# A second home for a seventh expert unit, in the columns of constants

### What is the reference?

```python
def hier_moe(hn, w_grp, w_exp, w_gate, w_up, w_down):
    ...
    g_logits = (xf @ w_grp).astype(jnp.float32)
    grp = jnp.argmax(g_logits, axis=-1).astype(jnp.int32)          # one group of 8 for each token
    ...
    top_p, top_i = lax.top_k(jax.nn.softmax(e_in, axis=-1), TOP_K_IN_GROUP)   # 2 of its 8 experts
    ...
    def expert_block(args):
        xb, e = args
        hh = jax.nn.silu(xb @ w_gate[e]) * (xb @ w_up[e])
        return hh @ w_down[e]

def first_block(...):
    ...
    for i in range(DEPTH):                                         # DEPTH = 2, 272 tokens, width 1024
        if i < N_A_LAYERS:
            h = h + short_conv_mixer(...)
        else:
            h = h + mla_mixer(...)                                 # latent attention
        h = h + hier_moe(...)                                      # 64 experts of width 256
    return rmsnorm(h, final_norm_g)[:, N_META:]

def reference(...):
    x = first_block(...)
    return second_block(x, ...)                                    # two layers: linear and sparse attention
```

### Which lines change?

`TWICE` goes from 7 to 6, so that unit 6 has two slots too. Its second slot is 2048 columns of the tile of constants, from `reset` to before `sinn`. These columns hold the scan's resets, the level masks (`lev`) and the tables `cosm`, `sinm`, `rotm` and `cosn`. They are no longer loaded at the beginning. Unit 6 of the second quad is loaded there ahead of each expert stage (`load_borrowed`), and the constants are loaded behind each stage (`give_back`). TensorE and VectorE wait for them at their next use, and three additions of masks move from the first expert stage to the start of the second block. The hunks left out change the count of `late_in` in two more waits.

```diff
@@ -38,7 +38,7 @@
 SLOT = 32
 ROUNDS = -(-T // SLOT)
 QU = 12
-TWICE = 7
+TWICE = 6
 MLA_SCALE = 192.0 ** -0.5
 NSA_SCALE = 128.0 ** -0.5
 MASKED = -1e30
@@ -289,10 +289,15 @@
 
         second_slots = arena[:, 0:4 * UNIT].rearrange("p (s n) -> p s n", n=UNIT)
 
+        borrowed = CONST_AT["reset"][0]
+        assert borrowed + UNIT <= CONST_AT["sinn"][0]
+
         def expert_slot(u, odd=False):
 
+            if odd and u == TWICE:
+                return consts[:, borrowed:borrowed + UNIT]
             if odd and u >= TWICE:
-                return x2_flat[:, 0:UNIT] if u == 10 else second_slots[:, 3 if u == 11 else u - TWICE, :]
+                return x2_flat[:, 0:UNIT] if u == 10 else second_slots[:, 3 if u == 11 else u - TWICE - 1, :]
             if u < RING:
                 return ring[:, u, :]
             return more_slots[:, u - RING, :] if u < QU - 1 else at_flat[:, :]
@@ -420,11 +425,21 @@
                         sp.wait_ge(*use)
                     sp.dma_start(expert_slot(u), experts[layer, 0, u]).then_inc(moe_sem[layer][f"landed{u}"], 16)
 
+            def load_borrowed(layer):
+
+                sp.wait_ge(moe_sem[layer][f"landed{TWICE}"], 16)
+                sp.dma_start(expert_slot(TWICE, True), experts[layer, 1, TWICE]).then_inc(moe_sem[layer][f"landed{TWICE}"], 16)
+
+            def give_back(use):
+
+                sp.wait_ge(*use)
+                sp.dma_start(expert_slot(TWICE, True), consts_in[:, borrowed:borrowed + UNIT]).then_inc(const_in, 16)
+
             def load_experts(layer):
                 m = moe_sem[layer]
                 experts_first(layer, [u for slot in (1, 2, 0) for u in (slot, PAIRS_OF_SLOTS + slot)])
                 sp.wait_ge(pr_done, 8 * layer + 8)
-                for u in range(TWICE, QU):
+                for u in range(TWICE + 1, QU):
                     if u == 10:
                         sp.wait_ge(route["lg_done"], layer + 1)
                     if u == 11:
@@ -467,27 +482,35 @@
                         free[u] = use
                     else:
                         free_more[u - RING] = use
+                return m["used"], last * (2 * QU) + (3 * QU + TWICE + 1)
 
             load_dense(*[(cv_pe, 2 * u + 2) for u in range(PAIRS_OF_SLOTS)])
-            sp.dma_start(consts[:, first_c:], consts_in[:, first_c:CONST_N]).then_inc(late_in, 16)
+            for at, end in ((first_c, borrowed), (borrowed + UNIT, CONST_N)):
+                sp.dma_start(consts[:, at:end], consts_in[:, at:end]).then_inc(late_in, 16)
             sp.dma_start(whole_small, consts_in[:, CONST_N:]).then_inc(late_in, 16)
             sp.dma_start(vecs[:, first_v:], vecs_in[:, first_v:]).then_inc(late_in, 16)
             for u in range(PAIRS_OF_SLOTS, 12):
                 load_dense((cv_pe, 2 * u + 2))
                 if u < PAIRS_OF_SLOTS + QU - RING:
                     experts_first(0, [RING + u - PAIRS_OF_SLOTS])
+            load_borrowed(0)
             load_dense(*[(pr_done, 2 * u + 2) for u in range(4)])
-            load_experts(0)
+            back = load_experts(0)
             load_dense(*[(ml["a_done"], u + 1) for u in range(3)])
+            give_back(back)
             experts_first(1, range(RING, QU))
             load_dense(*[(ml["pj_done"], n) for n in (8, 14, 18, 23, 26)])
+            sp.wait_ge(ml["q_ready"], 2)
+            load_borrowed(1)
             load_dense(*[(pr_done, 8 + 2 * u + 2) for u in range(4)])
-            load_experts(1)
+            back = load_experts(1)
             for layer in range(2):
                 for what, n in MAKES:
                     made = (b2["pj_done"], LAYER_TILES * layer + MADE[what, n])
                     if what in ("unit", "c1"):
                         load_dense(made)
+                    if layer == 0 and (what, n) == FIRST[PAIRS_OF_SLOTS - 1]:
+                        give_back(back)
                 load_dense(*[(b2["wo_done"], 16 * layer + 2 * u + 2) for u in range(8)])
             for c in range(0, DC, 2):
                 sp.wait_ge(b2["x_new"], 2 * DC + c + 2)
@@ -596,7 +619,7 @@
             def residual(layer, src, begin):
 
                 if layer == 0:
-                    t.next(late_in, 48)
+                    t.next(late_in, 64)
                     t.next(small_set, 4)
                     begin(0, range(7))
                     begin(1, range(7))
@@ -756,6 +779,7 @@
                         m = mm3(psum[:, 4 + c, 0:T], both(w, k, slice(c * P, c * P + P)), both(ml_qs, k, every), k, 8)
                 m.then_inc(ml["a_done"], 1)
                 t.next(ml["a_copied"])
+                t.next(const_in, 16)
                 mm(psum[:, 6, 0:T], C("rotm"), ml_kr, 0, 1).then_inc(ml["krot_done"], 1)
                 n_out = 0
 
...
@@ -1760,10 +1784,6 @@
                 tt(one, one, two, ALU.add)
                 tt(one, one, rep(pg, 8), ALU.mult)
                 over_groups(mo_w, one)
-                if layer == 0:
-                    lev = C("lev").rearrange("p (j t) -> p j t", j=7)
-                    for x in (lev[:, 4, :], lev[:, 5, :], C("ident")):
-                        tt(lev[:, MASK_OF[NEAR], :], lev[:, MASK_OF[NEAR], :], x, ALU.add)
                 if layer == 0:
                     for n in ("sinn", "sinc"):
                         ts(C(n)[0:16, :], C(n)[0:16, :], -1.0, ALU.mult)
@@ -1924,6 +1945,10 @@
                     carried()
                     lower_units(at + 3)
                     bounds()
+                    t.next(const_in, 16)
+                    lev = C("lev").rearrange("p (j t) -> p j t", j=7)
+                    for x in (lev[:, 4, :], lev[:, 5, :], C("ident")):
+                        tt(lev[:, MASK_OF[NEAR], :], lev[:, MASK_OF[NEAR], :], x, ALU.add)
                 lower_units(at + 5)
                 t.next(b2["sig_done"])
                 tt(b_g, b_g, rep(b_lbi[:, layer], SEQ), ALU.mult)
```

### Where does the old version spend its time?

One profiled execution on the slowest core, in us unless ns is written; L12 is line 12 of the kernel. 1 busy time (PEld: TensorE's weight loads), 2 busy tenths in 40 slices (PEclk: granted clock), 3 DMA queues, 4 the chain that ended last, 5 costly groups with the idle time before them and its releaser, 6 DMA issues.

```text
span 1832.3 us, 30962 instructions
## 1 busy us (share of the span) xinstructions
PE 1665.3 (91%) x12314; PEld 1199.3 (65%) x12314; DVE 831.7 (45%) x1503; ACT 648.6 (35%) x1169; POOL 62.9 (3%) x58
## 2 busy tenths in 40 slices
PE   8999788887879999978887878899999999999997
PEld 8995333342425869534242424499998989999897
DVE  5652121221214754322121212279866656886663
ACT  4432111111112643211111101166557645655763
POOL 1100000000001000000000000000001110000110
PEclk9999898888889999998888989999999999999999
DMA  8769999999999414999999999935542343554232
GB/s 311 241 263 414 422 422 421 421 422 422 421 421 418 163 64 158 415 422 422 421 421 421 422 421 421 409 116 169 177 162 93 99 155 126 173 170 155 93 116 92
DMA packets 89228, 526.48 MB, mean 287 GB/s; under 512 B 10032, under 2 KB 10288, under 8 KB 39728
## 3 DMA queue, kind: packets, MB, share of 16 engines
q1 hardware_dynamic: 89136, 525.19, 72.9%
HBM read 524.10 MB, written 1.05 MB: 287 GB/s over the span
## 4 chain that ended last, share of the span: by engine, by line
PE 59%; DMA 24%; SPq 8%; DVE 7%; ACT 2%; issue 1%; DVEq 0%
DMA arena<-experts 15%; PE banks L504 13%; PE banks L508 11%; PE banks L510 10%; PE banks L509 10%; DMA ring<-experts 9%; SPq L443 7%; PE banks L704 5%; PE banks L685 3%; PE banks L723 3%; DVE arena L1617 1%; DVE hT L1742 1%; DMA ring<-dense 1%; PE banks L565 1%; ACT arena L1456 1%
## 5 line engine op out<-in xcount | busy, mean ns | idle before, releaser
L508 PE MATMUL banks<-arena_parts,ring_parts 128*128 128x256 f32 (+1 forms) x1444 | 417.3, 289 | 7.3 <-ACT arena L1162 3.1
L510 PE MATMUL banks<-arena_parts,ring_parts 128*128 128x256 f32 (+1 forms) x1444 | 409.0, 283 | 0.0
L509 PE MATMUL banks<-arena_parts,ring_parts 128*128 128x256 f32 (+1 forms) x1444 | 408.4, 283 | 0.0
L504 PEld LDWEIGHTS banks<-arena 128*128 128x128 f32 (+1 forms) x2416 | 292.0, 191 | 56.1 <-issue 43.5
L704 PE MATMUL banks<-ring,arena 128*32 128x512 f32 x1536 | 232.5, 709 | 105.8 <-DMA ring<-experts 105.5
L504 PE MATMUL banks<-arena 128*128 128x128 f32 (+3 forms) x2416 | 325.2, 289 | 1.9 <-ACT arena L1162 1.4
L1162 ACT ACTIVATE arena<-banks 128x256 f32<-128x256 f32 (+9 forms) x366 | 156.7, 454 | 391.3 <-PE banks L716 153.3
L1597 DVE TENSOR_TENSOR ring_parts<-ring,ring_parts 128x1024 fp32r<-128x1024 f32 x204 | 245.2, 1236 | 100.1 <-ACT ring_parts L1162 88.3
L508 PEld LDWEIGHTS banks<-arena_parts,ring_parts 128*128 128x128 f32 x1444 | 272.5, 189 | 15.6 <-issue 7.9
L1162 ACT ACTIVATE ring_parts<-ring 128x1024 fp32r<-128x1024 f32 x208 | 215.8, 1057 | 176.5 <-DMA ring<-dense 176.0
L509 PEld LDWEIGHTS banks<-arena_parts,ring_parts 128*128 128x128 f32 x1444 | 272.8, 189 | 0.3
(11 more groups left out here) (223 smaller groups left out, 1570.3 us busy)
## 6 DMA issues: line engine op xcount, KB each, us to landing
ring<-experts SPq DMA_DIRECT2D x192, 1024.0 KB, 26.5
arena<-experts SPq DMA_DIRECT2D x160, 1024.0 KB, 22.1
ring<-dense SPq DMA_DIRECT2D x224, 512.0 KB, 4.8
at<-experts SPq DMA_DIRECT2D x16, 1024.0 KB, 24.0
x<-experts SPq DMA_DIRECT2D x16, 1024.0 KB, 22.5
consts<-consts_in SPq DMA_DIRECT2D x1, 1414.0 KB, 12.5
vecs<-vecs_in SPq DMA_DIRECT2D x1, 1125.5 KB, 14.5
hT<-h_in SPq DMA_DIRECT2D x2, 544.0 KB, 4.7
```

The source lines that it names most:

```text
L504: return pe.matmul(o, lhsT, rhs, start=(k == 0), stop=(k == n - 1))
L508: pe.matmul(o, lhsT[0], rhs[0], start=(k == 0), stop=False)
L509: pe.matmul(o, lhsT[0], rhs[1], start=False, stop=False)
L510: return pe.matmul(o, lhsT[1], rhs[0], start=False, stop=(k == n - 1))
```

### What were the times without the change?

| what | before |
|---|---|
| time, median of 3 runs | 1835.8 us (1835.74 to 1836.44) |
| the profiled execution: its time, its span | 1834.1 us, 1832.3 us |
| TensorE matmul busy | 1665.3 us (91%) |
| VectorE busy, ScalarE busy | 831.7 us (45%), 648.6 us (35%) |
| read from HBM | 524.10 MB, 287 GB/s over the span |
| 352 expert loads into ring and arena, each | 1024 KB |
| chain that ended last: TensorE, DMA, SyncE's queue | 59%, 24%, 8% |

### Did it help?

About level: a run takes 0.49% more time than it did.

The changed kernel took 1844.42 us (median of six runs, 1843.86 to 1845.48) against 1835.67 us for the kernel before in the same runs. The ratio is 1.0049, with a 95% interval of 1.0038 to 1.0060: 0.5% slower. The profiled execution took 1843.86 us, and its span was 1842.1 us, 9.8 us more than before.

What follows compares the result with a forecast made beforehand. It took both expert stages as bound by transfers at 421 GB/s. Earlier last waits would save 1.1 us (low clock) to 3.1 us (full clock), taken as 2.1 us, mask additions nothing: 1833.7 us, range 1831.0 to 1836.6 us.

Steps and rivals of the forecast that it cites:

- The step that failed: Ahead of each expert stage, one extra unit is fetched where DMA engines have room (share 0.01 at 690 to 700 us).
- The strongest contrary case: Second stage's borrowed load waits for rotated queries, delays output weights, VectorE's splitting stalls: 4 to 6 us lost (slower: 0.09).
- The expert stages: In both expert stages the last weight wait becomes unit 5's, 2.48 us earlier; gain 2.1 us together.
- the prediction's two cases: Expert stage gain: about 0.55 us at the first stage's low-clock pace, about 1.55 us at the second's full-clock pace.
- the third unit: Units 5, 6 and 7 run in a row, giving back 1.93 us at low clock or about 0.95 us at full.
- The mask additions: Three additions moved to the start of the last part, VectorE busy 12.88 of 20 us: nothing on the path.

### Why was the prediction wrong?

The prediction was 1833.7 us, hardly any change; the kernel took 1844.42 us, 0.5% more.

- **The main cause.** In the attention stage SyncE waits until the queries are rotated (646.97 us) before it issues the second stage's borrowed load, and the first attention output weight stands behind both in its program. The first half of that weight reached ScalarE at 653.79 us instead of 643.08 us. ScalarE has to split that weight (write its high part) before it copies the third head's query, TensorE starts the scores behind that copy, and so TensorE idled 12.88 us instead of 1.39 us. The attention stage grew from 149.66 to 160.96 us. With the borrowed load and its wait put behind the first three output weights the kernel took 1830.27 us, against 1836.49 us before in the same runs; with the loads left alone and only ScalarE's split moved behind two more query copies, 1831.73 us. The unchanged kernel with nothing but that wait added took 1847.39 us.
- **The step that failed.** The prediction said that the extra unit is fetched where the DMA engines have room, read that from a DMA share of 0.01 at 690 to 700 us, and so gave the fetch no term in its sum. Issued where it was, the fetch cost 11.30 us in the attention stage. Room in the engines was not the limit: the load went out at 647 us, not at 690, and the wait ahead of it in SyncE's program held back everything behind it. Before, SyncE issued the first attention output weight at 638.95 us, with the change at 647.35 us. The Trainium skill, "DMA: Bandwidth & Descriptors", section "Anatomy of one DMA — SWDGE (gpsimd) path", says that any semaphore wait happens on the issuing sequencer before dispatch. That section is about loads that GpSimd issues; the trace shows the same for SyncE, where two issues at 633.72 us are followed by none until 646.97 us.
- **The strongest contrary case.** The prediction did name this way to a slower time, the rotated queries' wait holding back the output weights, with 4 to 6 us (its 1839.7 us takes the upper end), and gave slower a chance of only 0.09. Place and cause were right, the engine was not: it expected VectorE's part of the split to stall, but ScalarE's part stands earlier in its program and ahead of work that TensorE needs. The size was about half of the 11.30 us measured: 8.15 us go with the wait and 3.15 us with the 1 MB load in front of the weight, as the kernel that kept the wait but moved the load behind three weights showed (attention stage 157.81 us, 1840.48 us in all).
- **The expert stages.** The prediction's gain was that the last wait of a stage comes one unit, 2.48 us, earlier, less the time of a third unit in the row that TensorE then runs without a wait: 1.93 us at the low clock, 0.95 us at the full one. It took 2.1 us for both stages together. The mechanism was right: the last wait in quad 14 is for unit 5 instead of unit 6. From the start of the stage it ends at 414.1 us in the first stage (547.92 less 133.81), where unit 6 came at 416.3 us (549.20 less 132.94); in the second at 414.7 us instead of 416.7 us. The row of units grew from 3.64 to 4.42 us in the first stage, at a granted clock of 0.51 and 0.62, and from 1.92 to 2.78 us in the second, at 1.00 both times. So this pair of traces gained 1.37 and 1.18 us, 2.55 us together. That this is near 2.1 us is in part luck: the prediction's two cases were 0.55 us for a stage like the first and 1.55 us for one like the second, one too low and the other too high.

  One pair of traces is too few here, for the row's price follows the clock of the moment: units 6 and 7 took 3.64 us at 0.50 in both stages of the kernel with only the wait added, and units 5, 6 and 7 took 2.78 us at 1.00 in the first stage of the kernel with the borrowed load behind the weights. In the mean of all six traces, four with the borrowing and two without, the last wait comes 2.6 and 2.4 us earlier, as the prediction said, but the row is only about 0.35 us longer. The stages gain 2.3 and 2.2 us, 4.5 us together. The term that was mis-sized is thus the third unit, and the gain was about twice the 2.1 us of the prediction. The two kernels without the attention loss gained 6.2 and 4.8 us in all; what is left beyond 4.5 us was not settled.
- **The mask additions.** The prediction priced the three additions that moved to the last part at nothing. That held: the last part of the kernel took 640.86 us against 640.68 us.

### What carries over to other kernels?

A queue's program order is a chain of its own: before a load with a new wait is put into it, look at what is issued behind that load and when its first user needs it, not at the idle share of the DMA engines. Here one wait moved the issue of the next weight from 638.95 to 647.35 us. Then follow that user's program: an engine that meets a late operand early in its order holds back its later work, also work that has nothing to do with the operand, as ScalarE did with a query copy for 12.87 us. Where a load for later must wait, put it behind the loads that are needed first, or let the consumer reach for the late operand later; here either one turned a loss of 0.5% into a gain of 0.2 to 0.3%.

### What did the runs show of the hardware?

TensorE was slow for a while after its long wait. These windows of the changed kernel are the wait, the first scores and what follows; the columns are the window, its length, the busy us of PE, PEld, DVE, ACT and POOL, the granted clock, the DMA share and GB/s:

```profile
643.50:656.40 12.90, 0.02 (x1) 0.00 (x0) 5.67 (x7) 2.43 (x4) 0.00 (x0) 0.63 0.44 163
656.40:661.00 4.60, 4.59 (x15) 2.82 (x15) 0.00 (x0) 1.25 (x1) 0.00 (x0) 0.55 0.02 4
661.00:664.00 3.00, 3.00 (x19) 1.96 (x18) 1.20 (x5) 1.36 (x6) 0.00 (x0) 1.00 0.00 0
```

The granted clock was 0.55 in the scores of the first head, near the lower of its two levels (1.2 GHz), and 1.00 from 661 us on. Before the change, the same 15 matmuls ran at 1.00 in 2.70 us:

```profile
645.70:648.40 2.70, 2.68 (x15) 1.71 (x15) 2.60 (x4) 1.27 (x1) 0.00 (x0) 1.00 0.02 6
```

So a stall of 12.88 us cost TensorE another 1.9 us of its own (4.60 less 2.70). The stage grew by 11.30 us and not by the 11.49 us of idle time plus these 1.9 us. Before, VectorE split another weight until 650.15 us, and the maxima of the first scores began behind it; after, that split was over before the scores came. The scores of the first head ended at 648.40 us before, and their maxima began only at 650.07 us; after, they ended at 661.0 us and the maxima began at 661.16 us. So some 1.7 us in which the scores lay ready before the change are gone, which is about the difference. No run tests this by itself.
